# Weight chunks of a hybrid decoder layer fetched in units of four and two, from HBM rows of 32 and 16 KB

## The chip, the cores and the metric

The kernel runs on the 8 cores of one Trainium2 chip. Each core runs the same program on its own inputs and the cores never talk to each other. The metric is the device time in microseconds (us) of the slowest core: 671.52 us for the kernel before, the median of three runs (671.46 to 672.53).

## What is computed

One decoder layer on 256 tokens of width 2048, in float32. It normalises x, projects it into the inputs of an mLSTM branch, of an attention branch and into two gates, runs both branches, merges them, and ends with an MLP:

```python
xn = rms_norm(x, norm_mix)
proj = xn @ w_in                                   # 2048 x 10248
qa, ka, va, oa, if_pre, qb, kb, vb, gates = jnp.split(proj, IN_SPLITS, axis=-1)
h_a = rms_norm(mlstm(qa, ka, va, if_pre), norm_h) * sigmoid(oa)
h_b = attention(rms_norm(qb), rms_norm(kb), vb)
g = sigmoid(gates)
merged = g[..., :2048] * (h_a @ w_branch_a) + g[..., 2048:] * (h_b @ w_branch_b)
x = x + merged @ w_out
hn = rms_norm(x, norm_mlp)
x = x + square(relu(hn @ w_up)) @ w_down           # 2048 x 8192, 8192 x 2048
```

## The kernel before

Each core takes 64 of the 256 tokens, and two cores share a group of tokens: they work out the same rows up to `w_up` and split the columns of `w_down`. So every core reads nearly all the weights once, from its own copy in HBM. They come as 208 **chunks** of 1 MB in the order in which TensorE wants them; a chunk is 128 partitions by 2048 float32. `SIZES` names the stages and their chunks: kb0 (chunks 0 to 3), qb (4 to 11), kb1 (12 to 15), g0, qa, ka (28 to 31), g1, oa, vb0, g2, vb1, g3, va, wb, wa (88 to 95), out, up, down (176 to 207). Chunks 0 to 95 lie in the tensor `w_front`, 96 to 207 in `w_back`, each chunk as one block of 128 rows of 8 KB.

**The ring.** The chunks land in an SBUF ring of 14 slots, chunk c in slot c % 14. SyncE (SP) issues all transfers on one queue, in the order of the chunks (lines 257 to 280). Chunk c may be issued once chunk c - 14 has been used, which SP reads from the semaphore `used` (line 268), that counts the chunks that TensorE is done with. Each slot has a semaphore, `landed`, raised by 16 when its transfer has landed. The last chunk comes in two halves of 512 KB (lines 273 and 274), the second with the semaphore `tail_landed`. Beside the weights SP issues x in four transfers with rows of 2 KB ahead of chunks 0 to 3, and behind chunk 94 a 512 KB transfer of the core's own rows of x, with rows of 4 KB (line 277).

**Who uses a chunk.** In most stages TensorE (PE) multiplies straight from the ring: `own_rows` waits for the chunk (`chunk(c)`, line 719), runs its 4 matrix products (line 736; the trace shows each float32 product as two matmuls, so 8 a chunk) and raises `used`. In kb0, kb1 and ka (`all_rows`) ScalarE and VectorE first split the chunk into a high and a low part, ScalarE waiting for the chunk in `split_weights` (line 359), and PE does three products for each part (lines 747, 750, 751). Between the stages PE has work that uses no chunk: transposes, scores, weighted sums of x.

The order of the work on each engine is the order of the code; there is no planner. At the end PE runs the stage down, VectorE adds x to the sum (line 713) and SP stores it (line 279).

```python
if c >= RING:
    sp.wait_ge(used, c - RING + 1)
src = w_front[c] if c < N_FRONT else w_back[c - N_FRONT]
sp.dma_start(ring[:, c % RING, :], src).then_inc(landed[c % RING], 16)
```

Of the kernel before, what the change touches and what calls it, by code (L numbers as in the profile page):

```python
# [25 lines left out]
P = 128  # L26
# [30 lines left out]
CHUNK = 2048  # L57
TAIL = CHUNK // 2
RING = 14
# [7 lines left out]
    _at += _n  # L67
N_CHUNKS = _at
N_FRONT = FIRST["out"]
END = {name: FIRST[name] + n for name, n in SIZES}  # L70
SPLIT = {"kb0": 0, "kb1": KT, "ka": 2 * KT}
SPLIT_SLOTS = 4
# [10 lines left out]
F32 = mybir.dt.float32  # L83
# [6 lines left out]
def build_program():  # L90
    nc = bass.Bass("TRN2", target_bir_lowering=False)
# [1 line left out]
    x_own = nc.dram_tensor("x_own_in", [P, NN * N], F32, kind="ExternalInput").ap()  # L93
    small_in = nc.dram_tensor("small_in", [P, N_SMALL], F32, kind="ExternalInput").ap()
    pos_in = nc.dram_tensor("pos_in", [P, S], F32, kind="ExternalInput").ap()
    w_front = nc.dram_tensor("w_front", [N_FRONT, P, CHUNK], F32, kind="ExternalInput").ap()
    w_back = nc.dram_tensor("w_back", [N_CHUNKS - N_FRONT, P, CHUNK], F32, kind="ExternalInput").ap()
    out = nc.dram_tensor("out_part", [P, N], F32, kind="ExternalOutput").ap()

    with ExitStack() as ctx:  # L100
        def sb(name, shape):
            return ctx.enter_context(nc.sbuf_tensor(name, shape, F32))

        def sem(name):
            return ctx.enter_context(nc.semaphore(name))
# [6 lines left out]
        ring = sb("ring", [P, RING, CHUNK])  # L112
# [100 lines left out]
        landed = [sem(f"landed{i}") for i in range(RING)]  # L213
# [4 lines left out]
        used = sem("used")  # L218
# [38 lines left out]
        @block.sync  # L257
        def _(sp):
            sp.dma_start(small[:, :], small_in).then_inc(small_landed, 16)
            x4 = x_rows[:, :].rearrange("p (m q n) -> p m q n", m=M, q=4)  # L260
            for c in range(N_CHUNKS):
                if c == 1:
                    sp.dma_start(pos, pos_in).then_inc(pos_landed, 16)
                if c < 4:

                    sp.dma_start(x4[:, :, c, :], x_in[c]).then_inc(x_landed[c], 16)
                if c >= RING:
                    sp.wait_ge(used, c - RING + 1)  # L268
                src = w_front[c] if c < N_FRONT else w_back[c - N_FRONT]
                if c < N_CHUNKS - 1:  # L270
                    sp.dma_start(ring[:, c % RING, :], src).then_inc(landed[c % RING], 16)  # L271
                else:
                    sp.dma_start(ring[:, c % RING, 0:TAIL], src[:, 0:TAIL]).then_inc(landed[c % RING], 16)
                    sp.dma_start(ring[:, c % RING, TAIL:CHUNK], src[:, TAIL:CHUNK]).then_inc(tail_landed, 16)
                if c == FIRST["wb"] + RING:
                    sp.wait_ge(y_made, 3 * Y_GROUPS)
                    sp.dma_start(x2.rearrange("p n c -> p (n c)"), x_own).then_inc(own_landed, 16)  # L277
            sp.wait_ge(out_made, 1)
            sp.dma_start(out, o_rows).then_inc(stored, 16)
            sp.wait_ge(stored, 16)  # L280
# [41 lines left out]
        def _(act):  # L322
            def keep_gate(i, bank):
                act.wait_ge(used, END[f"g{i}"])
                act.activation(gates[:, i, :], ps[:, bank, :], ACT.Sigmoid, scale=rstd_own).then_inc(gate_kept, 1)
# [17 lines left out]
            def keep_y(i):  # L343

                for g in range(0, Y_GROUPS, 2):
                    act.wait_ge(y_made, Y_GROUPS * i + g + 1)
                    for t in range(2):
                        last = act.activation(y[:, 2 * g + t, :, :],  # L348
                                              ps[:, Y_BANKS[g % 4], S * t:S * t + S].rearrange("p (j c) -> p j c", j=2),
                                              ACT.Copy, scale=col("g_mix", 2 * g + t))  # L350
                    last.then_inc(y_even, 1)

            def split_weights(stage, first, last):

                for k in range(first, last):
                    n = SPLIT[stage] + k
                    c = FIRST[stage] + k // 4
                    if k % 4 == 0:
                        act.wait_ge(landed[c % RING], 16 * (c // RING) + 16)
                    if n >= SPLIT_SLOTS:  # L360
                        act.wait_ge(split_used, n - SPLIT_SLOTS + 1)
                    a = N * (k % 4)
                    act.activation(w_parts[:, 0, n % SPLIT_SLOTS, :], ring[:, c % RING, a:a + N], ACT.Copy).then_inc(hi_made, 1)  # L363
# [12 lines left out]
            act.wait_ge(small_landed, 16)  # L376
            keep_xh(0, 2)
            split_weights("kb0", 0, 4)
            keep_xh(2, 4)
            split_weights("kb0", 4, 6)  # L380
            keep_xh(4, 6)
            split_weights("kb0", 6, 12)
            keep_xh(6, 8)
            split_weights("kb0", 12, 14)
# [75 lines left out]
            keep_gate(2, 0)  # L460
            act.wait_ge(used, END["vb0"])
            keep_y(1)
            keep_gate(3, 1)
            act.wait_ge(used, END["vb1"])
            keep_y(2)
# [250 lines left out]
        def _(pe):  # L716
            def chunk(c):

                pe.wait_ge(landed[c % RING], 16 * (c // RING) + 16)
                return ring[:, c % RING, :]  # L720

            def own_rows(c0, chunks, tiles, width, feat, dst, first=0, last=None, ready=None):


                k_end = chunks * tiles
                for i in range(first, chunks if last is None else last):
                    w = chunk(c0 + i)
                    for t in range(tiles):
                        k = tiles * i + t
                        if c0 + i == N_CHUNKS - 1 and t > 0:  # L730
                            pe.wait_ge(tail_landed, 16)
                        if ready is not None:
                            ready(k)
                        for h in range(HALVES):
                            a = (HALVES * t + h) * width
                            done = pe.matmul(dst(h), feat(k, h), w[:, a:a + width], start=k == 0, stop=k == k_end - 1)  # L736
                    done.then_inc(used, 1)
# [271 lines left out]
def packed(w, tiles):  # L1009

    k, n = w.shape
    return w.reshape(k // (P * tiles), tiles, P, n).transpose(0, 2, 1, 3).reshape(-1, P, tiles * n)


def front_stream(w_in, w_a, w_b):
    def cols(a, n):
        return w_in[:, a:a + n]

    def of_heads(a, width, j, heads):

        return np.concatenate([cols(a + width * (heads * h + j), width) for h in range(HALVES)], axis=1)

    def gate(i):
        return packed(cols(GATES + BLOCK * i, BLOCK), 2)

    def values_b(j):
        return packed(of_heads(VB, DH, j, JB), 8)

    parts = [packed(cols(KB, N), 4), packed(cols(QB, BLOCK), 2), packed(cols(KB + N, N), 4), gate(0), packed(cols(QA, N), 4),
             packed(cols(KA, N), 4), gate(1), packed(cols(OA, BLOCK), 2), values_b(0), values_b(1), gate(2), values_b(2),  # L1030
             values_b(3), gate(3)]
    parts += [packed(of_heads(VA, DV, j, JA), 4) for j in range(JA)]
    parts += [packed(w[:, BLOCK * n:BLOCK * n + BLOCK], 2) for w in (w_b, w_a) for n in range(NN)]
    return np.concatenate(parts, axis=0)


def back_stream(w_out, w_up, w_down, half):
    order = [(n + half) % NN for n in range(NN)]
    up = np.concatenate([w_up[BLOCK * n:BLOCK * n + BLOCK] for n in order], axis=0)
    parts = [packed(w_out[:, BLOCK * n:BLOCK * n + BLOCK], 2) for n in order]  # L1040
    parts += [packed(up[:, BLOCK * b:BLOCK * b + BLOCK], 2) for b in range(N_UP)]
    parts.append(packed(w_down[:, BLOCK * half:BLOCK * half + BLOCK], 2))
    return np.concatenate(parts, axis=0)


# [38 lines left out]
```

## Time and profile before

| | |
|---|---|
| median of three runs | 671.52 us (671.46 to 672.53) |
| profiled execution: its time, the span of its slowest core (core 5) | 673.2 us |
| its other cores | 663.5 to 672.1 us |
| PE busy (matmuls) | 506.8 us, 75% |
| VectorE, ScalarE, GpSimd busy | 93.5, 90.1, 8.9 us |
| DMA queue of SP | 221.23 MB, packets took 96.7% of 16 engines' span |

The profile is of one execution. Its page lists busy time by engine, the span in 40 slices with the DMA rate in each, the DMA queues, and the chain of work that ended last, followed back from the end. A group of instructions is named by line, engine, operation and tile; "x8" is a count. A wait is put down to what ended it. "Granted clock" is the share of 2.4 GHz that TensorE got. The DMA share is the mean busy share of the core's 16 DMA engines, in which a packet that waits for its data counts as busy.

### The profile page before, as it was taken

What the parts mean: (1) busy time and instruction counts of PE and PEld (TensorE: products, weight loads), DVE (VectorE), ACT (ScalarE), POOL (GpSimd) and SP (SyncE); (2) the same over time, 40 slices, a digit from 0 to 9 for tenths busy, and PEclk for the clock granted to TensorE, in tenths of its full rate; (3) what the DMA queues carried; (4) which work ended last, traced back from release to release, by engine and by line L of the source; (5) the groups of instructions that cost most, each with busy time, mean ns of one, the idle gap of its engine ahead of it and who ended that gap; (6) DMA issues with size and microseconds to landing.
All of it is one profiled execution on the core that took longest, in us unless ns stands there. A gap on an engine that the chain in (4) does not pass through costs nothing.

```text
span 673.2 us, 6901 instructions; the slowest of 8 cores (663.5 to 673.2 us)
## 1 busy us (share of the span) xinstructions
PE 506.8 (75%) x2686; PEld 243.1 (36%) x2686; DVE 93.5 (14%) x178; ACT 90.1 (13%) x193; POOL 8.9 (1%) x22
## 2 busy tenths in 40 slices
PE   6999999997979889665666666666756656666556
PEld 4756847633928466121222112112212212211112
DVE  4814314340201010000000000000000000000000
ACT  2635425350102011000000000000000000000000
POOL 0010000000000000000000000000000000000000
PEclk9999999999999999999989999999899999999999
DMA  8999999999999999999999999999999999999991
GB/s 248 337 336 341 331 339 342 342 344 336 333 344 343 342 340 329 339 340 347 344 331 345 336 346 341 339 341 334 339 349 340 343 336 336 342 336 346 335 306 53
DMA packets 31791, 221.66 MB, mean 329 GB/s; under 512 B 3472, under 2 KB 3728, under 8 KB 5264
## 3 DMA queue, kind: packets, MB, share of 16 engines
q1 hardware_dynamic: 31760, 221.23, 96.7%
q8 instruction: 22, 0.36, 0.2%
q14 instruction: 9, 0.07, 0.0%
HBM read 220.95 MB, written 0.26 MB: 329 GB/s over the span
## 4 chain that ended last, share of the span: by engine, by line
SPq 57%; PE 20%; DMA 20%; issue 2%; DVE 1%; ACT 1%; DVEq 0%; ACTq 0%
SPq L271 56%; DMA ring<-w_front 14%; PE ps L736 6%; DMA ring<-w_back 5%; PE ps L747 3%; PE ps L751 3%; PE ps L750 3%; PE ps L899 1%; PE ps L900 1%; PE ps L901 1%; DMA x_rows<-x_rows_in 1%; PE ps L768 1%; PE ps L812 1%; SPq L277 0%; SPq L268 0%
## 5 line engine op out<-in xcount | busy, mean ns | idle before, releaser
L736 PE MATMUL ps<-ring,x_rows 128*64 128x512 f32 x768 | 188.8, 610 | 107.4 <-DMA ring<-w_back 86.2
L736 PEld LDWEIGHTS ps<-ring,x_rows 128*64 128x64 f32 x768 | 55.8, 137 | 231.6 <-issue 231.6
L736 PE MATMUL ps<-ring,y 128*64 128x128 f32 (+2 forms) x640 | 90.2, 426 | 34.4 <-DMA ring<-w_back 34.4
L736 PE MATMUL ps<-ring,xT_own 128*64 128x512 f32 (+1 forms) x448 | 93.8, 565 | 13.7 <-DMA ring<-w_front 13.7
L736 PEld LDWEIGHTS ps<-ring,y 128*64 128x64 f32 x640 | 41.4, 136 | 82.1 <-issue 77.3
L736 PEld LDWEIGHTS ps<-ring,xT_own 128*64 128x64 f32 x448 | 31.6, 137 | 71.6 <-issue 69.1
L747 PE MATMUL ps<-w_parts,xh 128*128 128x512 f32 x96 | 39.0, 406 | 4.5 <-DVE w_parts L504 4.5
L750 PE MATMUL ps<-w_parts,xh 128*128 128x512 f32 x96 | 38.2, 398 | 0.0
L751 PE MATMUL ps<-w_parts,xl 128*128 128x512 f32 x96 | 38.1, 397 | 0.0
L504 DVE TENSOR_TENSOR w_parts<-ring,w_parts 128x512 fp32r<-128x512 f32 x48 | 31.8, 689 | 29.1 <-ACT w_parts L363 29.0
L363 ACT ACTIVATE w_parts<-ring 128x512 fp32r<-128x512 f32 x48 | 28.6, 630 | 29.3 <-PE ps L751 17.3
L486 ACT ACTIVATE late<-ps,x_r 128x512 f32<-128x512 f32 x8 | 5.5, 687 | 196.1 <-PE ps L736 170.1
L747 PEld LDWEIGHTS ps<-w_parts,xh 128*128 128x128 f32 x96 | 18.6, 193 | 9.2 <-issue 5.5
L751 PEld LDWEIGHTS ps<-w_parts,xl 128*128 128x128 f32 x96 | 18.5, 193 | 4.0
L750 PEld LDWEIGHTS ps<-w_parts,xh 128*128 128x128 f32 x96 | 18.6, 194 | 3.7
L899 PE MATMUL ps<-pT_hi,xn_hi 128*128 128x256 f32 x64 | 18.3, 286 | 0.0
L711 DVE COPY y<-ps 128x512 f32<-128x512 f32 x8 | 5.5, 692 | 91.0 <-PE ps L768 91.0
L900 PE MATMUL ps<-pT_lo,xn_hi 128*128 128x256 f32 x64 | 18.1, 283 | 0.0
L901 PE MATMUL ps<-pT_hi,xn_lo 128*128 128x256 f32 x64 | 18.1, 283 | 0.0
L658 DVE TENSOR_TENSOR y<-ps,small 128x512 f32<-128x512 f32 x12 | 8.3, 692 | 69.0 <-PE ps L901 69.0
L709 DVE TENSOR_TENSOR late<-late 128x512 f32<-128x512 f32 x8 | 5.5, 692 | 87.6 <-ACT late L486 87.6
L348 ACT ACTIVATE y<-ps,small 128x256 f32<-128x256 f32 x24 | 10.1, 470 | 22.1 <-PE ps L901 22.1
(149 smaller groups left out, 250.1 us busy)
## 6 DMA issues: line engine op xcount, KB each, us to landing
ring<-w_back SPq DMA_DIRECT2D x111, 1024.0 KB, 34.0
ring<-w_front SPq DMA_DIRECT2D x96, 1024.0 KB, 33.4
x_rows<-x_rows_in SPq DMA_DIRECT2D x4, 512.0 KB, 11.1
ring<-w_back SPq DMA_DIRECT2D x2, 512.0 KB, 29.5
x_rows<-x_own_in SPq DMA_DIRECT2D x1, 512.0 KB, 32.0
out_part<-early SPq DMA_DIRECT2D x1, 256.0 KB, 2.1
early<-pos_in SPq DMA_DIRECT2D x1, 128.0 KB, 7.6
small<-small_in SPq DMA_DIRECT2D x1, 92.5 KB, 2.5
```

The costliest lines, as they stand in the source:

```text
L271: sp.dma_start(ring[:, c % RING, :], src).then_inc(landed[c % RING], 16)
L348: last = act.activation(y[:, 2 * g + t, :, :], ps[:, Y_BANKS[g % 4], S * t:S * t + S].rearrange("p (j c) -> p j c", j=2), ACT.Copy, scale= ...
L363: act.activation(w_parts[:, 0, n % SPLIT_SLOTS, :], ring[:, c % RING, a:a + N], ACT.Copy).then_inc(hi_made, 1)
L504: dve.tensor_tensor(w_parts[:, 1, n % SPLIT_SLOTS, :], ring[:, (FIRST[stage] + k // 4) % RING, a:a + N], w_parts[:, 0, n % SPLIT_SLOTS, :] ...
L658: dve.tensor_tensor(y[:, 2 * g:2 * g + 2, :, :].rearrange("p t j c -> p t (j c)"), ps[:, Y_BANKS[g % 4], :].rearrange("p (t c) -> p t c", ...
L736: done = pe.matmul(dst(h), feat(k, h), w[:, a:a + width], start=k == 0, stop=k == k_end - 1)
L747: done = pe.matmul(ps[:, bank + m, :], xh[:, k, tokens], w_hi, start=k == 0, stop=False)
L750: pe.matmul(ps[:, bank + m, :], xh[:, k, tokens], w_lo, start=False, stop=False)
L751: done = pe.matmul(ps[:, bank + m, :], xl[:, k, tokens], w_hi, start=False, stop=k == KT - 1)
L899: pe.matmul(y_sum, xn_hi[:, a:a + P], weights_hi(m), start=m == 0, stop=False)
L900: pe.matmul(y_sum, xn_hi[:, a:a + P], weights_lo(m), start=False, stop=False)
L901: last = pe.matmul(y_sum, xn_lo[:, a:a + P], weights_hi(m), start=False, stop=m == M - 1)
```

## The change

The chunks are cut into 64 **units**. A lap of the ring of 14 slots is four units of 4, 4, 4 and 2 chunks. Chunks 0 to 3 stay alone, and so do the last two, 206 and 207; the unit ahead of them (204, 205) and the one at the end of `w_front` are cut to fit. That makes 43 units of four chunks, 15 of two and 6 of one. The host lays each unit out as 128 rows with its chunks one after another, so a row has 32, 16 or 8 KB. One transfer brings a unit: a partition's row goes to adjacent slots of the ring. A unit is issued when the last chunk that its slots held has been used, and it raises one semaphore, that of its first slot, when all of it has landed. PE and ScalarE still ask chunk by chunk, but each chunk now waits for its unit's landing. `used` is raised chunk by chunk as before.

```diff
+LAP = (4, 4, 4, 2)
+HEAD, LAST = 4, (N_FRONT, N_CHUNKS - 2, N_CHUNKS - 1)
+def landings(c):
+    return sum(1 for u in UNITS if u <= UNIT_OF[c] and u % RING == UNIT_OF[c] % RING)
...
-    w_front = nc.dram_tensor("w_front", [N_FRONT, P, CHUNK], F32, kind="ExternalInput").ap()
+    w_front = nc.dram_tensor("w_front", [N_FRONT * P * CHUNK], F32, kind="ExternalInput").ap()
...
-                if c >= RING:
-                    sp.wait_ge(used, c - RING + 1)
-                src = w_front[c] if c < N_FRONT else w_back[c - N_FRONT]
-                if c < N_CHUNKS - 1:
-                    sp.dma_start(ring[:, c % RING, :], src).then_inc(landed[c % RING], 16)
-                else:
+                if c in UNIT_SIZE:
+                    n = UNIT_SIZE[c]
+                    if c + n > RING:
+                        sp.wait_ge(used, c + n - RING)
+                    w, at = (w_front, c) if c < N_FRONT else (w_back, c - N_FRONT)
+                    src = w[P * CHUNK * at:P * CHUNK * (at + n)].rearrange("(p n) -> p n", p=P)
+                    if c < N_CHUNKS - 1:
+                        sp.dma_start(ring[:, c % RING:c % RING + n, :].rearrange("p s n -> p (s n)"),
+                                     src).then_inc(landed[c % RING], 16)
+                if c == N_CHUNKS - 1:
...
-                        act.wait_ge(landed[c % RING], 16 * (c // RING) + 16)
+                        act.wait_ge(landed[UNIT_OF[c] % RING], 16 * landings(c))
...
-                pe.wait_ge(landed[c % RING], 16 * (c // RING) + 16)
+                pe.wait_ge(landed[UNIT_OF[c] % RING], 16 * landings(c))
```

On SP, the transfers of the ring from chunk 3 to the end of `w_front` and the own rows of x behind them; before:

```order
L271 DMA ring<-w_front 128x2048 x11
L271 DMA ring<-w_front 128x2048 [waits used] x81
L277 DMA x_rows<-x_own_in 128x1024 [waits y_made]
L271 DMA ring<-w_front 128x2048 [waits used]
L271 DMA ring<-w_back 128x2048 [waits used] x111
```

and the same stretch now, cut to its ends:

```order
L309 DMA ring<-w_front 128x2048
L309 DMA ring<-w_front 128x8192 x2
L309 DMA ring<-w_front 128x4096
L309 DMA ring<-w_front 128x8192 [waits used] x3
L309 DMA ring<-w_front 128x4096 [waits used]
L309 DMA ring<-w_front 128x8192 [waits used] x3
L316 DMA x_rows<-x_own_in 128x1024 [waits y_made]
L309 DMA ring<-w_back 128x4096 [waits used]
```

Each row of 128x2048 is 1 MB; the rows of 128x8192 and 128x4096 bring four and two chunks at once, and no other transfer has changed its place.

On PE, the waits of the last eight chunks (stage down; `ps<-ring,y` is a product of a chunk with the turned rows of the MLP); before:

```order
L736 MATMUL ps<-ring,y 64x512 [waits upT_kept,landed4]
L736 MATMUL ps<-ring,y 64x512 [waits landed5]
L736 MATMUL ps<-ring,y 64x512 [waits landed6]
L736 MATMUL ps<-ring,y 64x512 [waits landed7]
L736 MATMUL ps<-ring,y 64x512 [waits landed8]
L736 MATMUL ps<-ring,y 64x512 [waits landed9]
L736 MATMUL ps<-ring,y 64x512 [waits landed10]
L736 MATMUL ps<-ring,y 64x512 [waits landed11]
L736 MATMUL ps<-ring,y 64x512 [waits tail_landed]
```

and now:

```order
L775 MATMUL ps<-ring,y 64x512 [waits upT_kept,landed4]
L775 MATMUL ps<-ring,y 64x512 [waits landed4]
L775 MATMUL ps<-ring,y 64x512 [waits landed8]
L775 MATMUL ps<-ring,y 64x512 [waits landed8]
L775 MATMUL ps<-ring,y 64x512 [waits landed10]
L775 MATMUL ps<-ring,y 64x512 [waits landed11]
L775 MATMUL ps<-ring,y 64x512 [waits tail_landed]
```

The chunks 200 to 203 (slots 4 to 7) now all wait for slot 4's semaphore, chunks 204 and 205 for slot 8's; the order of the products has not moved. The three products of each chunk that wait for nothing are left out in both.

## Rows read from the trace of the kernel before

**Rows 1.** The page: span, DMA in 40 slices, packets, SP's queue.
```profile
span 673.2 us, 6901 instructions; the slowest of 8 cores (663.5 to 673.2 us)
...
DMA  8999999999999999999999999999999999999991
GB/s 248 337 336 341 331 339 342 342 344 336 333 344 343 342 340 329 339 340 347 344 331 345 336 346 341 339 341 334 339 349 340 343 336 336 342 336 346 335 306 53
DMA packets 31791, 221.66 MB, mean 329 GB/s; under 512 B 3472, under 2 KB 3728, under 8 KB 5264
...
q1 hardware_dynamic: 31760, 221.23, 96.7%
```

**Rows 2.** The page: the chain that ended last, by line.
```profile
SPq L271 56%; DMA ring<-w_front 14%; PE ps L736 6%; DMA ring<-w_back 5%; PE ps L747 3%; PE ps L751 3%; PE ps L750 3%; PE ps L899 1%; PE ps L900 1%; PE ps L901 1%; DMA x_rows<-x_rows_in 1%; PE ps L768 1%; PE ps L812 1%; SPq L277 0%; SPq L268 0%
```

**Rows 3.** Line 271, SP's issues: duration in ns (min/median/max), first and last start.
```profile
L271 SPq DMA_DIRECT2D ring<-w_back x111: 402/2648/9805, 288.4 to 634.4; - x111
...
DMA to landing us min/median/max: 7.7/33.7/39.8
```

**Rows 4.** Windows, core 5: length, busy us (count) of five engines, PEclk, DMA share, GB/s.
```profile
50.00:650.00 600.00, 449.24 (x2396) 208.20 (x2394) 68.78 (x115) 67.14 (x140) 5.09 (x10) 0.99 1.00 339
```

**Rows 5.** Windows, the fastest stretch of 50 us found, on core 3.
```profile
500.00:550.00 50.00, 33.67 (x144) 10.57 (x144) 2.76 (x4) 1.37 (x2) 0.00 (x0) 1.00 1.00 345
```

**Rows 6.** Windows, the slowest stretch of 50 us found, on core 4.
```profile
50.00:100.00 50.00, 50.00 (x252) 30.26 (x250) 15.78 (x33) 19.38 (x49) 3.47 (x6) 1.00 0.99 334
```

**Rows 7.** Windows, core 5: at the start, and around the transfer of line 277.
```profile
3.00:21.00 18.00, 13.10 (x49) 10.11 (x48) 9.91 (x33) 7.53 (x15) 0.00 (x0) 1.00 0.95 302
290.00:302.00 12.00, 7.83 (x36) 2.54 (x34) 1.29 (x2) 0.00 (x0) 0.00 (x0) 1.00 1.00 345
302.00:313.00 11.00, 6.87 (x30) 1.89 (x26) 1.38 (x2) 0.00 (x0) 0.00 (x0) 1.00 1.01 343
313.00:325.00 12.00, 6.92 (x32) 2.44 (x34) 1.38 (x2) 0.60 (x1) 0.00 (x0) 1.00 0.99 346
```

**Rows 8.** Waits of SP from 20 to 140 us: total, times, longest.
```profile
SPq L268 <- PE ps L736: 32.3, 16, 6.3
SPq L268 <- PE ps L747: 20.7, 7, 4.3
```

**Rows 9.** Timeline of PE: start us, us, what; eight chunks of g0, a part in ka.
```profile
82.54 13.95 PE L736 MATMUL ps<-ring,xT_own 128*64 128x512 f32 x64
...
107.47 0.39 PE L747 MATMUL ps<-w_parts,xh 128*128 128x512 f32 x1
...
108.15 0.39 PE L747 MATMUL ps<-w_parts,xh 128*128 128x512 f32 x1
```

**Rows 10.** Timeline of the end, core 5: start us, us, what, [idle before <-releaser].
```profile
656.51 1.94 PE L736 MATMUL ps<-ring,y 128*64 128x512 f32 x8 [1.58 <-DMA ring<-w_back]
658.93 1.94 PE L736 MATMUL ps<-ring,y 128*64 128x512 f32 x8 [0.48 <-DMA ring<-w_back]
661.40 1.94 PE L736 MATMUL ps<-ring,y 128*64 128x512 f32 x8 [0.53 <-DMA ring<-w_back]
663.88 1.94 PE L736 MATMUL ps<-ring,y 128*64 128x512 f32 x8 [0.54 <-DMA ring<-w_back]
666.35 3.65 PE L736 MATMUL ps<-ring,y 128*64 128x512 f32 x16 [0.53 <-DMA ring<-w_back]
...
670.11 0.69 DVE L713 TENSOR_TENSOR early<-x_rows,ps 128x512 f32<-128x512 f32 x1 [83.15 <-PE ps L736]
670.87 0.35 SPq L279 DMA_DIRECT2D out_part<-early  x1
```

**Rows 11.** Timeline of PE in the middle, core 5.
```profile
340.15 1.94 PE L736 MATMUL ps<-ring,x_rows 128*64 128x512 f32 x8 [1.02 <-DMA ring<-w_back]
344.15 5.35 PE L736 MATMUL ps<-ring,x_rows 128*64 128x512 f32 x16 [2.06 <-DMA ring<-w_back]
```

**Rows 12.** Windows, core 5, PE alone: length, busy us, PEclk, DMA share, GB/s.
```profile
345.00:349.00 4.00, 4.00 (x16) 0.65 1.01 340
```

More of the change, by code:

```diff
@@ L69, with cut_into_units @@
 N_FRONT = FIRST["out"]
+LAP = (4, 4, 4, 2)
+HEAD, LAST = 4, (N_FRONT, N_CHUNKS - 2, N_CHUNKS - 1)
+def cut_into_units():
+    first, size = [], {}
+    c = 0
+    while c < N_CHUNKS:
+        slot, at = c % RING, 0
+        for n in LAP:
+            if at <= slot < at + n:
+                break
+            at += n
+        n = at + n - slot
+        if c < HEAD:
+            n = 1
+        for end in LAST:
+            if c + n > end > c:
+                n = end - c
+        first.append(c)
+        size[c] = n
+        c += n
+    return first, size
+UNITS, UNIT_SIZE = cut_into_units()
+UNIT_OF = {c: u for u in UNITS for c in range(u, u + UNIT_SIZE[u])}
+def landings(c):
+    return sum(1 for u in UNITS if u <= UNIT_OF[c] and u % RING == UNIT_OF[c] % RING)
 END = {name: FIRST[name] + n for name, n in SIZES}
@@ L95, in build_program @@
     pos_in = nc.dram_tensor("pos_in", [P, S], F32, kind="ExternalInput").ap()
-    w_front = nc.dram_tensor("w_front", [N_FRONT, P, CHUNK], F32, kind="ExternalInput").ap()
-    w_back = nc.dram_tensor("w_back", [N_CHUNKS - N_FRONT, P, CHUNK], F32, kind="ExternalInput").ap()
+    w_front = nc.dram_tensor("w_front", [N_FRONT * P * CHUNK], F32, kind="ExternalInput").ap()
+    w_back = nc.dram_tensor("w_back", [(N_CHUNKS - N_FRONT) * P * CHUNK], F32, kind="ExternalInput").ap()
     out = nc.dram_tensor("out_part", [P, N], F32, kind="ExternalOutput").ap()
@@ L1012, in packed, with in_units @@
     return w.reshape(k // (P * tiles), tiles, P, n).transpose(0, 2, 1, 3).reshape(-1, P, tiles * n)
+def in_units(chunks, at):
+    return np.concatenate([chunks[u - at:u - at + UNIT_SIZE[u]].transpose(1, 0, 2).reshape(-1) for u in UNITS
+                           if at <= u < at + len(chunks)])
 def front_stream(w_in, w_a, w_b):
@@ L1033, in front_stream @@
     parts += [packed(w[:, BLOCK * n:BLOCK * n + BLOCK], 2) for w in (w_b, w_a) for n in range(NN)]
-    return np.concatenate(parts, axis=0)
+    return in_units(np.concatenate(parts, axis=0), 0)
 def back_stream(w_out, w_up, w_down, half):
@@ L1042, in back_stream @@
     parts.append(packed(w_down[:, BLOCK * half:BLOCK * half + BLOCK], 2))
-    return np.concatenate(parts, axis=0)
+    return in_units(np.concatenate(parts, axis=0), N_FRONT)
 def kernel(x, norm_mix, w_in, b_if, norm_h_mlstm, norm_q_moba, norm_k_moba, w_branch_a, w_branch_b, w_out, norm_mlp, w_up,
```

## The prediction

> **What bounds the kernel now.** I read the page's DMA part first. From the second slice on, the transfers never pause: the busy digit is 9 to the last slice but one, at 329 to 349 GB/s [rows 1]. Over 600 us the 16 DMA engines are busy all the time and move 339 GB/s [rows 4]. So the time is bytes over rate. SP's queue moves 221.23 MB [rows 1], and 221.23 MB / 339 GB/s = 652.6 us; the other 20 us of the 673.2 are the start, a slower stretch near the end and a tail. A chunk of 1.0486 MB takes 3.09 us at this rate.
>
> The chain that ended last seems to say something else, that SP's issuing is 56% of the path [rows 2]. It is the same thing seen from the queue. An issue takes 2.6 us at the median, because SP is held until the queue has room, and lands 33.7 us later [rows 3]; 33.7 / 3.09 is 11 chunks under way. Fewer issues would not shorten anything.
>
> PE is the other candidate. Eight chunks without a pause take 13.95 us [rows 9], 1.72 us each, well under 3.09; PE waits for DMA before nearly every chunk of the end [rows 10]. It outlasts the transfers only in the first 140 us, where splitting and side work make SP wait 32.3 + 20.7 us for free slots [rows 8], which the 11 chunks under way cover.
>
> Is 339 GB/s a limit of this core's DMA engines? The end says no. From 656.51 us on, PE starts a chunk each time one has landed, and the starts lie 2.42 to 2.48 us apart [rows 10], or 424 GB/s, with the same 1 MB transfers and 8 KB rows. Earlier the spacing is 3.09. The likeliest reading is that another core that drew on the same memory had just finished: what holds the rate down in the middle is shared, not a cost per transfer or per row of this core.
>
> The profiled execution's own time is its span, 673.2 us, 1.7 over the median of 671.5 that I add my terms to.
>
> **The change, part by part.**
>
> *Issues.* 209 transfers of the ring become 65. Of the 144 that go, each cost SP about 2.6 us of being held, but no DMA engine stood idle for it (share 1.00 [rows 4]). Cost and gain: nothing; the queue of 33.7 us hides it. A unit of four is held longer, which delays only SP.
>
> *Rate.* This is the term that the change can win or lose, and no row shows a 32 KB row. The nearest are rows of other lengths under the same load. The transfer of line 277, 512 KB in rows of 4 KB, travels between 302 and 313 us; the rate there is 343 GB/s, against 345 and 346 on either side [rows 7]. Rows of 2 KB (x) travel between 3 and 21 us: 302 GB/s, but at a DMA share of 0.95, and at the start of all cores. So halving the row from 8 to 4 KB costs under 1% on half a megabyte in some 3.7, and longer rows should bring less still. I take no change of rate: 0. The bounds come from how much the rate wanders with nothing changed: the best 50 us stretch that I found has 345 GB/s [rows 5], the worst 334 [rows 6]. All the way at 345 the stream would take 641.2 us, 11.4 less; at 334, 662.4, 9.8 more.
>
> The Trainium skill (HBM Reference, Specifications) gives about 358 GB/s as a core's share when two cores read one stack; the 339 here lies 5% under it. By that figure the stream could shrink to an estimated 618 us, 35 less, if row length were what keeps it below.
>
> *Slots freed by units.* A unit waits until the last of its slots is free, and PE waits until the last of its chunks is there. In steady state a unit of four takes 12.4 us to come and PE 6.9 us to use, while the other ten chunks of the ring, 31 us of transfers, are under way. Cover: plenty. The tight place is ka. PE multiplies each of a chunk's four parts with two halves of the tokens, and these eight steps follow each other every 0.68 us [rows 9], so a chunk takes 5.4 us. The unit that follows (42 to 45) goes out 3 x 5.4 = 16 us after its first slot is free, and PE itself starts ka later, since chunk 28 now waits for chunk 31: up to 3 x 3.09 = 9 us. Of 33.7 us under way some 8 to 9 us remain, so the engines don't run dry. Price nothing; if they ran dry there and at the two other such places by a few us each, some 10 us, which the range holds. PE ends these stages 5 to 9 us later than before, and catches up, being faster than DMA afterwards.
>
> *The end.* Nothing catches up there. On core 5, the slowest, PE starts chunk 203 at 658.93 [rows 10], as soon as it has landed. Now PE may start chunk 200 only then. Four chunks at 1.72 us end at 665.8; chunks 204 and 205 have landed by then (PE started 205 at 663.88) and end at 669.2; 206 at 671.0; 207 at 672.7, and 0.2 us until the last result. Before, PE ended at 666.35 + 3.65 = 670.0 [rows 10]. **Plus 2.9 us**. On a core whose last chunks come every 3.09 us, PE has caught up by chunk 207: plus 0.4. The slow cores set the time, and core 5 is of the first kind: 2.9.
>
> *TensorE's clock.* After an idle stretch of 2.06 us at 342 us, two chunks take 5.35 us [rows 11] where 1.72 + 1.94 = 3.66 is usual, and the granted clock falls to 0.65 over 345 to 349, between 1.2 and 2.4 GHz [rows 12]: 1.7 us lost. Now PE idles 12.4 - 6.9 = 5.5 us ahead of every unit of four, longer than there, so I expect this at most units. In the middle it is hidden: 6.9 + 1.7 = 8.6 is under 12.4. Ahead of chunk 200 it is not: **plus 1.7 us**. Bounds: 0, if the clock holds; 3.4, if it stays low for two such pieces.
>
> Sum: 671.5 + 0 + 2.9 + 1.7 = **676.1 us**. The forecast's own range is 672 to 680.
>
> **The rivals.**
>
> *Faster: the shared memory serves longer rows better.* Price: at 345 GB/s throughout, 676.1 - 11.4 = 664.7 us. For it: the rate lies 20% under the 424 GB/s of the end, so something is lost in the sharing, and the 302 GB/s at the start goes with the shortest rows. Against it: 4 KB rows did as well as 8 KB ones [rows 7]. It decides from 342 GB/s on: the stream then takes 646.9 us, 5.7 less, which outweighs the 4.6 us of the end and passes 0.2%.
>
> *No change.* A rate of 341 to 342 pays for the end, or the last units come at 3.09 us spacing on the core that ends last and the clock holds: 670.2 to 672.8 us.
>
> *Slower by the rate.* The 16 engines read rows of different partitions at the same time. These rows now start 32 KB apart in place of 8, a larger power of two, and may meet in the same part of the memory more often. Price by the worst stretch: 676.1 + 9.8 = 685.9 us. For it: the rate wanders by 3% with the place in the stream though all transfers look alike [rows 5, 6]. Against: nothing ties that to the distance of rows.
>
> The Trainium skill (DMA: Bandwidth & Descriptors, Latency and other measured facts) states such a loss: copies of tiles of 16 KiB rows ran at 214 GB/s a direction, at 207 with rows 512 KiB apart and at 103 with 4 MiB. By its smallest loss, 3%, an estimate for this stream is 22 us more; no run here shows it yet.
>
> *TensorE at 1.2 GHz throughout.* If the clock stayed low through a burst, four chunks at twice 1.72 us would take 13.8 us, more than the 12.4 in which they come, and PE would bound the last 370 us: some 30 units x 1.4, about 42 us, so 718 us. The clock came back behind one such chunk [rows 11], so I give it little.
>
> *The row is cut again into packets of 8 KB.* Then the rate is what it was and only the end counts: the forecast's time.
>
> **How the numbers follow.** A measurement of this kernel tells 0.2% (1.3 us) from no change. Rate unchanged, the end longer (with or without cut rows): 0.42. Faster: 0.34. No change: 0.12. Slower by the rate: 0.10. TensorE slow throughout: 0.02. So faster 0.34, same 0.12, slower 0.54. The likeliest is 676. The range, 662 to 685, reaches to both rates' prices, a little beyond the best stretch and to the worst; I leave some 0.08 below it and 0.07 above. As cases of both signs hold much of the chance, the likeliest one's range alone is 672 to 680.
>
> **What the profile after would show.** If rows travel whole: 43 x 128 + 15 x 128 + 5 x 128 + 256 = 8320 packets of the ring in place of 26752; with 144 x 16 = 2304 semaphore writes fewer the page's count falls from 31791 to about 11 thousand (29 thousand or more if rows are cut). SP's issues no longer held 2.6 us, its waits for `used` in their place. The rate from 50 to 650 us at 338 to 340 (342 and over: the faster rival; 335 and under: the slower). The DMA share at 0.99 or more in every 50 us window, those of 100 to 200 us above all. PE in bursts of 6.9 to 8.6 us with idle time of 4 to 5.5 us between, the granted clock below 1 in many of them. On the slowest core PE without a pause from unit 200 to the end, some 4 to 6 us behind the last landing, where it is about 1.2 now (670.0 less 666.35 + 2.47). I am wrong if the rate moves by over 0.7% either way, or if the slices show DMA gaps before 300 us.

## The result and the profile after

The changed kernel takes 677.69 us (median of 4 runs, 675.87 to 683.66), the kernel before in the same comparison 672.02 (671.46 to 672.84). The ratio is 1.0104 with a 95% interval of 1.0073 to 1.0135: slower, by 5.7 us between the medians and by about 7 us by the ratio. The profiled execution's span is 676.6 us, on core 1.

The page of the kernel after, cut to the rows that answer to [rows 1] and [rows 2]: span, busy PE, two rows of 40 slices (granted clock, rate), packets, SP's queue, the chain by engine and by line, and the two largest groups of transfers with the median from issue to landing.

```profile
span 676.6 us, 6620 instructions; the slowest of 8 cores (668.3 to 676.6 us)
...
PE 576.8 (85%) x2686; PEld 279.3 (41%) x2686; DVE 93.4 (14%) x178; ACT 90.3 (13%) x193; POOL 8.9 (1%) x22
...
PEclk7998998888888888898767777777786876768779
...
GB/s 249 331 334 336 338 333 340 330 324 319 322 345 304 334 341 336 303 312 322 350 328 343 343 344 329 342 336 344 344 339 336 334 350 344 341 340 327 358 326 150
DMA packets 11053, 221.64 MB, mean 328 GB/s; under 512 B 1168, under 2 KB 1424, under 8 KB 2960
...
q1 hardware_dynamic: 11024, 221.22, 97.6%
...
DMA 50%; PE 47%; SPq 1%; issue 0%; DVE 0%; ACT 0%; DVEq 0%; ACTq 0%
...
ring<-w_back SPq DMA_DIRECT2D x23, 4096.0 KB, 33.3
ring<-w_front SPq DMA_DIRECT2D x20, 4096.0 KB, 25.8
```

Rows travel whole, as the packets show: 11053 in place of 31791. The queue no longer holds SP, and PE has become half of the chain. PE's busy time has grown by 70 us with the same products; the granted clock, whose digits mostly stand at 7 and 8 where they stood at 9, goes with it. The rate has fallen to 303 to 324 GB/s in seven of the slices between 135 and 321 us. There a unit lands 25.8 us after its issue, in the second half 33.3: less is under way in the front.

Core 1 by windows, in the columns of [rows 4]:

```profile
50.00:350.00 300.00, 275.68 (x1550) 163.26 (x1550) 54.57 (x93) 60.24 (x128) 4.35 (x8) 0.85 0.99 328
350.00:650.00 300.00, 238.05 (x822) 79.46 (x823) 14.05 (x22) 6.95 (x12) 0.74 (x2) 0.75 1.00 341
150.00:200.00 50.00, 50.00 (x300) 28.82 (x298) 12.62 (x16) 12.86 (x23) 0.00 (x0) 0.81 0.99 328
200.00:250.00 50.00, 50.00 (x384) 33.03 (x380) 3.64 (x6) 4.88 (x11) 0.00 (x0) 0.81 0.98 321
250.00:300.00 50.00, 50.00 (x314) 29.80 (x312) 4.33 (x7) 5.97 (x15) 0.89 (x2) 0.86 0.99 322
```

From 150 to 300 us PE never pauses, and its clock stands at 0.81 up to 250 us, neither of its two levels, and at 0.86 in the mean behind that. Six cores look like this (0 to 3, 6, 7: 328 to 334 GB/s from 50 to 350 us); cores 4 and 5 keep a clock of 0.92 and 338 to 339 GB/s. The mean of the eight is 332.8 in place of 339.3 there, and 342.0 in place of 339.6 from 350 to 650. In time: 300 x 6.5 / 339.3 = 5.7 us lost in the front, 300 x 2.4 / 342 = 2.1 us won behind it.

What PE without a pause does to the transfers is plainest on core 6. First the rows of SP's waits from 180 to 215 us (total, times, longest), then its issues of that stretch, then four windows of one microsecond:

```profile
SPq L305 <- PE ps L775: 34.9, 3, 22.2
```

```profile
L309 SPq DMA_DIRECT2D ring<-w_front x3: 328/328/328, 199.7 to 213.1; - x3
```

```profile
199.00:200.00 1.00, 1.00 (x20) 1.00 (x18) 0.00 (x0) 0.00 (x0) 0.00 (x0) 0.81 0.61 262
200.00:201.00 1.00, 1.00 (x19) 1.00 (x16) 0.00 (x0) 0.00 (x0) 0.00 (x0) 0.81 0.06 16
201.00:202.00 1.00, 1.00 (x20) 1.00 (x18) 0.00 (x0) 0.00 (x0) 0.00 (x0) 0.81 0.00 0
202.00:203.00 1.00, 1.00 (x20) 1.00 (x18) 0.00 (x0) 0.00 (x0) 0.00 (x0) 0.81 1.48 524
```

SP waits 22.2 us for the last slot of a unit and issues at 199.7 us; by then the ring has almost nothing left to bring, and for two microseconds almost nothing moves. From 181 to 195 us PE is at the attention products, which use no chunk and so free no slot; in the four windows shown it works without a pause on chunks that have landed before.

The end of core 1, to set against [rows 10]: PE from the landing of unit 200 to the last product, its weight loads at the start of that stretch, and VectorE's last step (start us, us, what).

```profile
657.77 15.60 PE L775 MATMUL ps<-ring,y 128*64 128x512 f32 x64 [2.72 <-DMA ring<-w_back]
```

```profile
658.65 0.27 PEld L775 LDWEIGHTS ps<-ring,y 128*64 128x64 f32 x2 [0.59 <-issue]
659.50 0.27 PEld L775 LDWEIGHTS ps<-ring,y 128*64 128x64 f32 x2 [0.59 <-issue]
...
661.60 0.16 PEld L775 LDWEIGHTS ps<-ring,y 128*64 128x64 f32 x2 [0.27 <-issue]
662.03 0.16 PEld L775 LDWEIGHTS ps<-ring,y 128*64 128x64 f32 x2 [0.27 <-issue]
```

```profile
673.48 0.69 DVE L752 TENSOR_TENSOR early<-x_rows,ps 128x512 f32<-128x512 f32 x1 [79.49 <-PE ps L775]
```

One step, a pair of weight loads with its two matmuls, takes 0.85 us behind the pause and 0.43 from 661 us on: the two levels of the clock, 1.2 and then 2.4 GHz. The eight chunks take 15.60 us in place of 13.95 [rows 9]. The last transfer of core 1 lands at 668.9 us, so PE ends 4.4 us behind it; over the eight cores this lag is 2.4 to 5.7 us, mean 4.3. Before it was 1.3 on every core.

### The profile page after: what moved, and what is told of

The parts are those of the page before. It is cut to its first block, busy times and chain, and to the rows that moved or that the text cites. A ratio compares the mean times of both kernels' runs of the same rounds, so it can differ in the third digit from the quotient of the medians.

```text
span 676.6 us, 6620 instructions; the slowest of 8 cores (668.3 to 676.6 us)
## 1 busy us (share of the span) xinstructions
PE 576.8 (85%) x2686; PEld 279.3 (41%) x2686; DVE 93.4 (14%) x178; ACT 90.3 (13%) x193; POOL 8.9 (1%) x22
## 2 busy tenths in 40 slices
DMA packets 11053, 221.64 MB, mean 328 GB/s; under 512 B 1168, under 2 KB 1424, under 8 KB 2960
## 4 chain that ended last, share of the span: by engine, by line
DMA 50%; PE 47%; SPq 1%; issue 0%; DVE 0%; ACT 0%; DVEq 0%; ACTq 0%
DMA ring<-w_back 40%; PE ps L775 33%; DMA ring<-w_front 10%; PE ps L786 2%; PE ps L790 2%; PE ps L789 2%; PE ps L938 2%; PE ps L940 2%; PE ps L939 2%; PE ps L807 1%; SPq L309 0%; SPq L301 0%; PE ps L905 0%; PE ps L925 0%; PE ps L866 0%
## 5 line engine op out<-in xcount | busy, mean ns | idle before, releaser
L775 PE MATMUL ps<-ring,x_rows 128*64 128x512 f32 x768 | 223.3, 746 | 59.8 <-DMA ring<-w_back 47.8
L775 PEld LDWEIGHTS ps<-ring,x_rows 128*64 128x64 f32 x768 | 71.8, 167 | 199.8 <-issue 199.6
L775 PE MATMUL ps<-ring,y 128*64 128x128 f32 (+2 forms) x640 | 105.4, 497 | 19.8 <-DMA ring<-w_back 19.8
L775 PE MATMUL ps<-ring,xT_own 128*64 128x512 f32 (+1 forms) x448 | 105.0, 632 | 2.8 <-DMA ring<-w_front 2.8
L775 PEld LDWEIGHTS ps<-ring,y 128*64 128x64 f32 x640 | 50.1, 159 | 73.9 <-issue 67.6
L775 PEld LDWEIGHTS ps<-ring,xT_own 128*64 128x64 f32 x448 | 35.2, 150 | 67.7 <-issue 65.2
L786 PE MATMUL ps<-w_parts,xh 128*128 128x512 f32 x96 | 40.8, 424 | 11.5 <-DVE w_parts L543 11.5
L790 PE MATMUL ps<-w_parts,xl 128*128 128x512 f32 x96 | 39.9, 416 | 0.0
L789 PE MATMUL ps<-w_parts,xh 128*128 128x512 f32 x96 | 39.9, 416 | 0.0
L786 PEld LDWEIGHTS ps<-w_parts,xh 128*128 128x128 f32 x96 | 19.8, 206 | 16.3 <-issue 12.3
L789 PEld LDWEIGHTS ps<-w_parts,xh 128*128 128x128 f32 x96 | 19.8, 206 | 4.0
L938 PEld LDWEIGHTS ps<-pT_hi,xn_hi 128*128 128x128 f32 x64 | 14.1, 220 | 1.5 <-issue 1.5
## 6 DMA issues: line engine op xcount, KB each, us to landing
ring<-w_back SPq DMA_DIRECT2D x23, 4096.0 KB, 33.3
ring<-w_front SPq DMA_DIRECT2D x20, 4096.0 KB, 25.8
```

The lines of the kernel that those rows point to most:

```text
L786: done = pe.matmul(ps[:, bank + m, :], xh[:, k, tokens], w_hi, start=k == 0, stop=False)
L789: pe.matmul(ps[:, bank + m, :], xh[:, k, tokens], w_lo, start=False, stop=False)
L790: done = pe.matmul(ps[:, bank + m, :], xl[:, k, tokens], w_hi, start=False, stop=k == KT - 1)
L938: pe.matmul(y_sum, xn_hi[:, a:a + P], weights_hi(m), start=m == 0, stop=False)
```

## The experiments

Three theories stood at the start, by the letters that the expectations use. **A**: PE's backlog behind the last units is most of the loss. **B**: rows of 32 KB slow the stream. **C**: slots that come free by whole units leave too little under way before 350 us. The second batch set **W**, that waiting for whole units brings the slow front, as PE falls late, gets a clock near 0.81 and frees slots late, against **T**, that a transfer of 4 MB is itself worse. "Lag" is how far PE ends behind the last landing; rates are means from 50 to 350 (front) and 350 to 650 us (back). Ratios are to the kernel before, with 95% intervals.

**1. The last 14 chunks singly** (e1_tail_single), otherwise the kernel after:

```diff
-HEAD, LAST = 4, (N_FRONT, N_CHUNKS - 2, N_CHUNKS - 1)
+HEAD, LAST, TAIL_AT = 4, (N_FRONT, N_CHUNKS - RING), N_CHUNKS - RING
...
-        if c < HEAD:
+        if c < HEAD or c >= TAIL_AT:
```

> The last 14 chunks (194 to 207) come one by one again, in 8 KB rows; the units ahead of them stay. Theory A (PE's backlog behind the last units is most of the loss): PE ends about 1.2 to 2 us behind the last landing instead of 4.5 to 5.1, and the time falls by 3 to 4.5 us, to a ratio of 1.003 to 1.006 against the kernel before. Theory B (rows of 32 KB slow the stream) and theory C (slots freed by whole units leave too little under way before 350 us): the ratio stays at 1.008 to 1.012, since all but 14 chunks still come in units.

Measured 675.41 us, 1.0077 [1.0048, 1.0105]. That lies between what A and what B and C gave. The lag falls to 1.2 to 3.4 us, 2.4 us less in the mean; the front stays at 328 to 332 GB/s. So the end is a part of the loss and not most of it. The intervals of this run and of the kernel after overlap: the gain is read from the lag, not from the time.

**2. Whole units, rows of 8 KB** (e2_rows_8k): the kernel after with the chunks of a unit stored one behind the other; the transfer of 4 MB takes four rows of 8 KB for each partition, 1 MB apart.

```diff
-src = w[P * CHUNK * at:P * CHUNK * (at + n)].rearrange("(p n) -> p n", p=P)
+src = w[P * CHUNK * at:P * CHUNK * (at + n)].rearrange("(s p n) -> p s n", s=n, p=P)
...
```

> The same 64 units, waits and transfers, but the chunks of a unit lie one behind another in HBM, so that a transfer of 4 MB has rows of 8 KB. Theory B: the loss of the stream goes and only the end is left, ratio 1.004 to 1.006. Theories A and C: nothing changes against the changed kernel, ratio 1.008 to 1.012, with the same burst pattern on PE and the same dip below 330 GB/s between 200 and 350 us on the cores whose TensorE clock is low; packets 29 thousand instead of 11 thousand.

Measured 688.98 us, 1.0264 [1.0233, 1.0294], slower than any of the theories gave. Core 0, front and back:

```profile
50.00:350.00 300.00, 276.62 (x1550) 162.60 (x1544) 54.26 (x93) 59.31 (x127) 4.34 (x8) 0.84 0.99 326
350.00:650.00 300.00, 234.83 (x816) 77.33 (x814) 14.05 (x22) 7.54 (x13) 0.74 (x2) 0.74 0.99 331
```

The back, which runs at 341 to 344 GB/s in the kernel after, falls to 331 to 337 on the eight cores. So within a transfer of 4 MB one row of 32 KB does better than four of 8 KB that lie 1 MB apart: the reverse of B. Whether the length or the place of the rows does it, this run does not tell apart.

**3. Issue by units, wait by chunks** (e3_issue_by_unit): SP waits as after, then issues a unit's chunks as single 1 MB transfers; PE waits for each chunk.

```diff
-                        sp.dma_start(ring[:, c % RING:c % RING + n, :].rearrange("p s n -> p (s n)"),
-                                     src).then_inc(landed[c % RING], 16)
+                    for i in range(n if c < N_CHUNKS - 1 else 0):
...
+                        sp.dma_start(ring[:, (c + i) % RING, :], one).then_inc(landed[(c + i) % RING], 16)
...
```

> SP still waits for a whole unit's slots, but then issues one transfer of 1 MB with its own semaphore for each chunk, rows of 8 KB; PE waits chunk by chunk. Theory A: the end is as before, PE 1.2 us behind the last landing, ratio 0.999 to 1.002. Theory C: the dip before 350 us stays, ratio 1.002 to 1.005. Theory B: ratio 0.999 to 1.002, as no long row is left.

Measured 671.59 us, 1.0004 [0.9985, 1.0023]; 339 GB/s, clock 0.98 to 0.99, lag 1.3. Freeing slots by fours costs nothing by itself: C alone falls.

**4. Rows 32 KB apart** (e5_pitch_32k): the layout of after, all else as before; each chunk is a 1 MB transfer of 8 KB rows out of the unit's block.

```diff
+u, n = UNIT_OF[c], UNIT_SIZE[UNIT_OF[c]]
...
+src = w[P * CHUNK * at:P * CHUNK * (at + n)].rearrange("(p s n) -> p s n", p=P, s=n)[:, c - u, :]
```

> The changed kernel's layout in HBM, with everything else as before: every chunk is its own transfer of 128 rows of 8 KB, which now lie 32 KB apart (16 or 8 KB in the smaller units), and its slot is freed and awaited by itself. If the distance of the rows costs rate (the slower rival of the prediction): 331 to 336 GB/s from 50 to 650 us and a ratio of 1.004 to 1.015. Theories A and C: 338 to 340 GB/s and a ratio of 0.998 to 1.002.

Measured 668.15 us, 0.9953 [0.9933, 0.9973]: faster than before, which no theory gave. The rate up to 650 us is no higher (337 to 340 GB/s). The difference stands at the end. Core 5 before, and core 5 here:

```profile
650.00:655.00 5.00, 3.30 (x16) 0.79 (x12) 0.00 (x0) 0.00 (x0) 0.00 (x0) 1.00 0.98 285
655.00:660.00 5.00, 3.00 (x14) 1.15 (x16) 0.00 (x0) 0.00 (x0) 0.00 (x0) 1.00 0.32 131
660.00:665.00 5.00, 3.93 (x19) 1.14 (x16) 0.00 (x0) 0.00 (x0) 0.00 (x0) 1.00 0.11 48
```

```profile
650.00:655.00 5.00, 2.87 (x14) 0.63 (x10) 0.00 (x0) 0.00 (x0) 0.00 (x0) 1.00 1.00 360
655.00:660.00 5.00, 3.29 (x16) 1.19 (x18) 0.00 (x0) 0.00 (x0) 0.00 (x0) 1.00 0.88 280
```

Before, the DMA engines are busy to 0.32 and 0.11 while the last chunks trickle in: in the mean that is five and then two of the 16 at work. With rows 32 KB apart they stay busy together for longer, and the eight spans lie 2.8 us apart on average in place of 5.3. Why they do is not settled.

**5. Units in the back alone** (e6_units_back): chunks 96 to 193 in units, the rest singly; the edit is that of experiment 1 with HEAD = N_FRONT. **6. Units in the front alone** (e7_units_front): chunks 4 to 95, TAIL_AT = N_FRONT.

> Units only for chunks 96 to 193, chunk by chunk ahead of them and behind. Theory W (the loss beside the end arises before 300 us, where PE has little to spare, waits for whole units, gets a granted clock near 0.81 and frees slots late): the rate from 50 to 350 us is back at 338 to 340 GB/s at a granted clock of 0.95 to 1, from 350 to 630 us it is 341 to 344 as in the changed kernel, and the ratio is 0.995 to 1.000. Theory T (a transfer of 4 MB is itself worse): ratio 1.003 to 1.006.

> Units only for chunks 4 to 95, chunk by chunk from 96 on. Theory W: the whole dip stays, 328 to 333 GB/s from 50 to 350 us at a granted clock of 0.85 to 0.88, then 339 to 340 at a clock near 1; ratio 1.006 to 1.010, about that of the kernel with the last 14 chunks alone. Theory T: half of the loss, ratio 1.002 to 1.005, and no lower rate before 350 us than the transfers' share explains.

Back alone: 668.37 us, 0.9952 [0.9935, 0.9968], 338 to 341 GB/s everywhere although the granted clock of the back is 0.76 to 0.81; lag 1.3 to 2.5. Front alone: 676.09 us, 1.0065 [1.0046, 1.0085], front 329 to 333 GB/s, lag 1.3 on seven cores. So the loss in the stream is the front's, T falls, and units in the back alone gain; as the rate there hardly moves, the way in which they gain is not settled.

**7. The back's units and the rows of experiment 4 together** (e9_back_and_pitch):

```diff
+    if N_FRONT <= u < N_CHUNKS - RING:
...
+        MOVES[u] = UNIT_SIZE[u]
...
+src = src[:, CHUNK * (c - u):CHUNK * (c - u + n)]
```

> The changed kernel's layout in HBM throughout (rows 32 KB apart), but whole units only for chunks 96 to 193; the others come as 1 MB transfers of 8 KB rows. If what the layout alone gave (0.9953) and what units in the back give add up: ratio 0.990 to 0.996. If the layout alone did by chance or by evening out the cores what long rows do too: 0.995 to 1.000.

Measured 668.5 us, 0.9947 [0.993, 0.9964]: the two gains do not add, as together they would give 0.9905.

**8. PE waits by units** (e11_wait_by_unit): transfers and freeing as before, PE and ScalarE wait for all chunks of a unit.

```diff
...
-                pe.wait_ge(landed[c % RING], 16 * (c // RING) + 16)
+                for i in range(UNIT_OF[c], UNIT_OF[c] + UNIT_SIZE[UNIT_OF[c]]):
+                    pe.wait_ge(landed[i % RING], 16 * (i // RING) + 16)
```

> Layout, transfers of 1 MB, semaphores and the freeing of slots are those of the kernel before; only PE and ScalarE wait, at a unit's first chunk, for all chunks of the unit. Theory W: waiting alone brings the loss: PE in bursts, granted clock 0.75 to 0.88, PE 3 to 5 us behind the last landing; ratio 1.006 to 1.012, with 330 to 336 GB/s from 50 to 350 us. Theory T: only the end is longer, the rate 339 GB/s throughout, ratio 1.003 to 1.006.

Measured 676.37 us, 1.0073 [1.0047, 1.01]. Core 0 from 150 to 300 us:

```profile
150.00:300.00 150.00, 150.00 (x994) 92.20 (x992) 20.60 (x29) 23.06 (x45) 0.89 (x2) 0.83 1.00 338
```

The ratio is one that W gave, but its way there is not: PE has no pause and the same low clock as after, yet the rate is whole on all cores (338 to 340 GB/s), so waiting alone does not slow the front. All of the loss lies at the end, where the lag is 5.1 to 8.6 us.

**9. Freeing and waiting by units** (e13_free_and_wait): experiments 3 and 8 in one, with 1 MB transfers of 8 KB rows.

```diff
+                    for i in range(n if c < N_CHUNKS - 1 else 0):
...
+                        sp.dma_start(ring[:, (c + i) % RING, :], one).then_inc(landed[(c + i) % RING], 16)
...
+                for i in range(UNIT_OF[c], UNIT_OF[c] + UNIT_SIZE[UNIT_OF[c]]):
+                    pe.wait_ge(landed[i % RING], 16 * (i // RING) + 16)
```

> Issue and freeing by units, PE and ScalarE waiting for the whole unit, but transfers of 1 MB with rows of 8 KB one chunk behind the other: all of the change but the long transfer and its row. If freeing in units and waiting for units together are the whole cause: ratio 1.007 to 1.013, 328 to 334 GB/s from 50 to 350 us on the cores whose granted clock is under 0.88, and a PE that ends 2.4 to 6 us behind the last landing. If the dip of the front needs the 4 MB transfer: 1.004 to 1.008 with 338 to 340 GB/s from 50 to 350 us, as where PE alone waited for units.

Measured 678.94 us, 1.0098 [1.0071, 1.0124]: the loss of the change, without one long transfer or row. From 50 to 350 us the eight cores move 324 to 334 GB/s. Core 0 from 150 to 300 us, and its transfers issued in that stretch (count, size, median us to landing); behind them the same two rows of experiment 3, and the second of experiment 8:

```profile
150.00:300.00 150.00, 150.00 (x981) 92.11 (x978) 22.97 (x34) 24.67 (x51) 0.89 (x2) 0.81 0.96 321
```

```profile
ring<-w_front SPq DMA_DIRECT2D x47, 1024.0 KB, 16.0
```

```profile
150.00:300.00 150.00, 128.41 (x962) 78.59 (x958) 15.97 (x27) 16.42 (x38) 0.89 (x2) 1.00 1.00 339
```

```profile
ring<-w_front SPq DMA_DIRECT2D x44, 1024.0 KB, 32.5
```

```profile
ring<-w_front SPq DMA_DIRECT2D x48, 1024.0 KB, 18.1
```

SP's rule is the same in 9 and 3. Where PE is on time, 32.5 us of transfers stand between an issue and its landing; where it is late, 16.0, and the engines idle 4% of the time (339 x 0.96 = 325, close to the 321). With slots freed one by one behind a PE as late, in experiment 8, it is 18.1 us, and the DMA share is 1.00: less under way is not yet a loss; it becomes one where the slots come back four at a time. In time experiment 9 is not told from experiment 8, as their intervals overlap: its lag is shorter, 2.8 to 6.9 us.

**10. Units of two** (e4_pairs_16k): the kernel after with seven pairs a lap, rows of 16 KB.

```diff
-LAP = (4, 4, 4, 2)
+LAP = (2, 2, 2, 2, 2, 2, 2)
```

> As the kernel after, but every lap is seven units of two (rows of 16 KB). If units (slots freed late, PE idle and then bursting) are the cause, half the unit is well under half the loss: 0.998 to 1.004, 336 to 339 GB/s from 50 to 350 us, a granted clock from 50 to 350 us above 0.88, PE at the end 1.3 to 3 us behind the last landing. If the long transfer or row as such slows the front: 1.005 to 1.010 with 328 to 335 GB/s there.

Measured 668.64 us, 0.9956 [0.993, 0.9983], below the 0.998 to 1.004 expected of units as the cause. Core 0:

```profile
50.00:350.00 300.00, 291.27 (x1588) 169.76 (x1586) 55.50 (x94) 61.37 (x130) 4.33 (x8) 0.82 1.00 340
350.00:650.00 300.00, 214.34 (x830) 73.66 (x828) 13.37 (x21) 6.22 (x10) 0.74 (x2) 0.89 1.00 343
```

Even here two cores fall to 0.82 with a PE that is 97% busy, but slots come free in twos and nothing is lost. The lag is 1.6 to 4.0 us.

**11. Products ahead of the end** (e10_busy_ahead_of_the_end): the kernel after with 14 products that nobody uses ahead of the wait for chunk 200, to keep the clock up.

```diff
+            for _ in range(14):
+                pe.matmul(ps[:, 1, 0:P], both[:, :], ident[:, :], start=True, stop=True)
```

> As the kernel after, with 14 extra 128x128 products of PE put ahead of its wait for chunk 200 (their result is used by nobody). If the low clock behind that wait is part of the loss at the end: the four chunks behind it take 7 to 8 us in place of 10, PE ends 0.4 to 3 us behind the last landing in place of 2.4 to 5.7, and the time falls by 1 to 2 us, ratio 1.006 to 1.009. If the clock does not answer to these products or the lag is only the four chunks that come at once: lag as before, ratio 1.009 to 1.012.

Measured 678.36 us, 1.0099 [1.0061, 1.0137]: no gain that can be told. On six cores the last eight chunks now take 13.95 us, as on core 0; on cores 4 and 5 17.0, and these two end last (lag 5.0 and 5.4 us, 2.4 to 3.3 on the six). Their timeline rows, core 0 and core 5, and a window of core 5:

```profile
650.65 13.95 PE L775 MATMUL ps<-ring,y 128*64 128x512 f32 x64 [0.95 <-DMA ring<-w_back]
...
655.72 17.04 PE L775 MATMUL ps<-ring,y 128*64 128x512 f32 x64 [0.47 <-DMA ring<-w_back]
```

```profile
660.00:665.00 5.00, 5.00 (x22) 1.87 (x20) 0.00 (x0) 0.00 (x0) 0.00 (x0) 0.81 0.89 316
```

The half clock behind the pause is gone where the products run, and with it 1.65 us (15.60 less 13.95). On cores 4 and 5 the other loss, 0.81 for the whole stretch (13.95 / 0.81 = 17.2), takes its place, and the time of the slowest core stays. Whether the products themselves called it forth is open.

**12. Rows 56 KB apart** (e8_pitch_56k): as experiment 4, with blocks of seven chunks, so that the distance is no power of two.

```diff
+LAP = (7, 7)
```

> The kernel before with 1 MB transfers and rows of 8 KB, read from blocks of seven chunks, so that a transfer's rows lie 56 KB apart, no power of two. If the gain at 32 KB (0.9953) comes from the rows of a transfer being spread over more of HBM: 0.993 to 0.998, the spans of the eight cores within 4 us. If it belongs to 32 KB: 0.998 to 1.002, cores 5 us apart as before. If the distance harms: over 1.003.

Measured 670.11 us, 0.9971 [0.9956, 0.9987]. The eight cores' spans lie 2.9 us apart on average (5.1 before). The gain does not belong to 32 KB alone; whether it is smaller here, the intervals do not tell.

## Why the prediction was right or wrong

The time came out within 2 us of the forecast and on the side it gave. That it came so near is in part luck: one term of the sum that was priced at nothing was not nothing, the end was smaller than priced, and the two misses are of opposite sign.

*Issues*: right. An issue takes 0.33 us, and SP's being held was worth nothing.

*Rate*: 0 was taken as the price of rows and transfers, and the runs bear it out within 0.7%: the back moves 342.0 GB/s in place of 339.6, 338 to 341 where the same units have 8 KB rows in 1 MB transfers (experiment 9), and 339 to 341 too in experiment 5, so that how much of the 0.7% the long row earns is not settled. But one reading behind this step was wrong. The 424 GB/s taken from the starts of PE at the end [rows 10] was no rate: in those microseconds core 5 moved 131 GB/s at a DMA share of 0.32 (experiment 4). The last chunks landed one after another while few engines still moved anything; what a core could move alone, their spacing does not show, and that the limit in the middle is shared does not follow from it.

*Slots freed by units*: the step that failed, in its sentence that PE "catches up, being faster than DMA afterwards". From 150 to 300 us core 5 before has 125.3 us of PE work at full clock:

```profile
150.00:300.00 150.00, 125.34 (x946) 77.44 (x942) 14.56 (x25) 14.88 (x35) 0.89 (x2) 1.00 0.99 339
```

At 0.81 that is 125.3 / 0.81 = 154.7 us, more than the stretch has. A PE that is late by a unit works without a pause, at 0.81, and so stays late; then slots come free late, and four at a time, and the engines run dry. Experiment 9 against 3 and 8 shows that it takes both: late PE alone (8) and freeing by fours alone (3) leave the rate at 338 or more. The bound that I set on running dry, some 10 us, held: 5.7 us in the mean of the cores, 9.7 on core 1 (300 x 11 / 339). How far the lost rate is idle engines, and how far time inside packets that count as busy, stays open for the kernel after: its share falls by 1% on core 1 where its rate falls by 3%.

Which comes first, the clock or the lack of pauses? No run held one of them while it changed the other, but rows of both kernels speak for the clock. Cores 5 and 6 of the kernel after from 130 to 170 us, and core 0 of the kernel before:

```profile
130.00:170.00 40.00, 40.00 (x200) 20.81 (x199) 14.65 (x19) 15.11 (x25) 0.00 (x0) 1.00 0.99 333
```

```profile
130.00:170.00 40.00, 40.00 (x171) 20.84 (x171) 13.81 (x17) 14.47 (x24) 0.00 (x0) 0.81 0.97 328
```

```profile
100.00:150.00 50.00, 50.00 (x236) 32.49 (x234) 21.00 (x31) 21.15 (x37) 0.00 (x0) 0.81 1.00 344
150.00:200.00 50.00, 50.00 (x346) 31.74 (x344) 7.60 (x14) 8.98 (x17) 0.00 (x0) 0.81 1.00 335
```

Core 5 works without a pause as core 6 does, but at 1.00; it catches up, and from 150 to 300 us it moves 338 to 340 GB/s with the same units. So the low clock looks like a part of the cause too, though no run set it. And cores 0 and 1 of the kernel before stand at 0.81 without a pause and without one unit, at a whole rate, where each slot comes back by itself. What puts one pair of cores at 0.81 and leaves another at 1.00 is not known.

The Trainium skill (TensorE: Matmul & The Clock Gate, Seeing it yourself) tells of a state of its own at 13/16 of 2.4 GHz, 0.81, set by a limit on current that takes a whole die. The trace agrees with the value, 0.81 for 100 us on end. It disagrees on the die: from 150 to 250 us cores 4 and 5 run at 0.93 to 1.00 beside cores 6 and 7 at 0.81.

*TensorE's clock*: the sentence "in the middle it is hidden" holds for the back, where the mean clock is 0.75 on core 1 and the rate 341, and for experiment 5. In the front it failed as told above. At the end the step was right: 15.60 less 13.95 is 1.65 us, against the 1.7 that were added.

*The end*: 2.9 + 1.7 = 4.6 us were added; the lag grew by 3.0 us in the mean, 3.1 on core 1, at most 4.4. The backlog was over-sized, since the forecast let the last chunks come 2.45 us apart, as the starts in [rows 10]; on core 1 they came 2.8 apart ((668.9 - 657.8) / 4), so PE had more time.

The sum as it came out, slowest core to slowest core over the runs, is some 7 us: 3.0 of lag; 2.4 for transfers that end later in the mean (the cores' mean span grows by 5.4 us, from 667.3 to 672.7, less the lag); the rest because the cores lie further apart, 7.9 us in place of 5.2, and the slowest counts. The lag is from the profiled execution, the others from the spans of all runs.

*The rivals.* Faster by the rate: no; its price would have needed 345 GB/s, the back reached 342. Slower by the distance of rows: refuted, experiments 4 and 12 are faster. The Trainium skill (DMA: Bandwidth & Descriptors, Latency and other measured facts) gives 512 KiB as the smallest distance with a loss, 207 in place of 214 GB/s; the runs agree in so far as nothing is lost at 32 and 56 KB. Experiment 2 loses rate, but there the rows of one partition lie 1 MB apart and those of neighbouring partitions 8 KB, which is another case. TensorE at half clock throughout: no, the mean clock from 350 to 650 us is 0.75 to 0.86. The signs that I named as proving me wrong came in part: from 50 to 650 us the rate fell by 0.6% in the mean of the cores, on core 1 from 340 to 335 GB/s, and in the front the mean fell by 1.9%; the 40 slices show no gap, but the rows of one microsecond do before 300 us, and the DMA share, forecast at 0.99 or more, is 0.96 to 0.98 on core 6 from 150 to 300 us.

## What to carry to other kernels

When a ring is handed out in larger units, price the two sides together. Here slots that come back late cost nothing alone, and a consumer that starts late cost 0.7% alone, all of it at the end; neither slowed the stream. Together, and with the consumer at a clock of 0.81, they did. Before calling a stage hidden, divide its compute at full clock by 0.81 and see whether it still fits the transfers' time. Units of two, units only where the consumer has slack (experiment 5), or rows further apart with everything else unchanged all gave 0.995 to 0.997; larger was not better.

## What the runs showed of the hardware beside that

- A 4 MB transfer whose rows of 8 KB lie 1 MB apart moves 331 to 337 GB/s, one with rows of 32 KB 341 to 344, single 1 MB transfers of 8 KB rows 339 to 340.
- A distance of 32 or 56 KB between the rows of a 1 MB transfer leaves the rate alone and keeps the DMA engines busy together for longer: 280 and 265 in place of 131 GB/s from 655 to 660 us on core 5.
- TensorE shows three levels here: 0.50 behind a pause, 0.81 over long stretches without one, and 1.00. The 0.81 goes by pairs of cores: in the kernel after, 4 and 5 stand at 0.93 to 1.00 from 150 to 250 us and the other six at 0.81; in the kernel before, 0 and 1 stand at 0.81 from 100 to 200 us and the other six at 0.97 to 1.00.
